# DMA and VectorE order at the two turns of each squared-ReLU MLP in a two-layer decoder kernel

**Trace summary.** One profiled execution on the slowest core, in us unless ns is written; L12 is line 12 of the kernel. 1 busy time (PEld: TensorE's weight loads), 2 busy tenths in 40 slices (PEclk: granted clock), 3 DMA queues, 4 the chain that ended last, 5 costly groups with the idle time before them and its releaser, 6 DMA issues. The chain is left out here.

```text
span 2332.7 us, 41472 instructions
## 1 busy us (share of the span) xinstructions
PE 2251.5 (97%) x16886; PEld 2149.1 (92%) x16886; DVE 1566.6 (67%) x2516; ACT 1072.2 (46%) x2058; POOL 498.0 (21%) x403
## 2 busy tenths in 40 slices
PE   8999999999999999999989999999999999999989
PEld 7989898888999999999989877869999999999988
DVE  6555555569765566888966666565855666798873
ACT  4233222245766664433423454254666664343435
POOL 1000000013222223114312011013122223123323
PEclk9999999999999999999999999999999999999999
DMA  4111121102233336656631312101233336665541
GB/s 130 37 51 57 51 70 40 43 23 65 93 100 103 111 111 238 231 190 204 206 127 48 100 28 53 37 10 46 92 103 101 111 105 217 225 224 182 201 154 75
DMA packets 220928, 256.28 MB, mean 110 GB/s; under 512 B 27687, under 2 KB 144340, under 8 KB 220708
## 3 DMA queue, kind: packets, MB, share of 16 engines
q1 hardware_dynamic: 220596, 253.61, 33.4%
q10 hardware_dynamic: 144, 0.02, 0.0%
HBM read 211.84 MB, written 46.93 MB: 111 GB/s over the span
## 5 line engine op out<-in xcount | busy, mean ns | idle before, releaser
L2762 PE MATMUL acc<-t_hi,w_hi 128*128 128x264 f32 x1568 | 448.5, 286 | 23.0 <-DVE w_lo L1670 23.0
L2764 PE MATMUL acc<-t_hi,w_lo 128*128 128x264 f32 x1568 | 448.7, 286 | 0.0
L2763 PE MATMUL acc<-t_lo,w_hi 128*128 128x264 f32 x1568 | 448.7, 286 | 0.0
L2762 PEld LDWEIGHTS acc<-t_hi,w_hi 128*128 128x128 f32 x1568 | 297.8, 190 | 26.4 <-DVE w_lo L1670 26.4
L2764 PEld LDWEIGHTS acc<-t_hi,w_lo 128*128 128x128 f32 x1568 | 296.5, 189 | 0.0
L2763 PEld LDWEIGHTS acc<-t_lo,w_hi 128*128 128x128 f32 x1568 | 296.4, 189 | 0.0
L2728 PE MATMUL acc<-x_lo,w_hi 128*128 128x264 f32 x896 | 254.6, 284 | 0.0
L2729 PE MATMUL acc<-x_hi,w_lo 128*128 128x264 f32 x896 | 254.5, 284 | 0.0
L2727 PE MATMUL acc<-x_hi,w_hi 128*128 128x264 f32 x896 | 254.4, 284 | 0.0
L2483 PE MATMUL acc<-x_hi,w_hi 128*128 128x352 f32 x576 | 193.1, 335 | 1.4 <-DVE pair L1955 1.4
L2727 PE MATMUL acc<-T_hi,w_hi 128*128 128x264 f32 x672 | 190.9, 284 | 0.2
(11 more groups left out here) (396 smaller groups left out, 5705.2 us busy)
## 6 DMA issues: line engine op xcount, KB each, us to landing
w_raw<-in_w_down SPq DMA_DIRECT2D x72, 512.0 KB, 5.0
w_raw_odd<-in_w_down SPq DMA_DIRECT2D x70, 512.0 KB, 4.9
b<-h_rows SPq DMA_DIRECT2D x42, 528.0 KB, 6.3
w_third<-in_w_down SPq DMA_DIRECT2D x34, 512.0 KB, 4.5
h_rows<-z_even SPq DMA_DIRECT2D x32, 528.0 KB, 2.7
w_raw<-in_w_up SPq DMA_DIRECT2D x32, 512.0 KB, 4.6
w_raw_odd<-in_w_up SPq DMA_DIRECT2D x32, 512.0 KB, 5.2
w_raw<-in_w_mlstm_in SPq DMA_DIRECT2D x24, 512.0 KB
```

Of the source, the lines that this page charges most:

```text
L2762: T.matmul(out[:, h], hi[:, c, rows], mh[:, c, v], start=(g == 0 and c == 0), stop=False)
L2763: T.matmul(out[:, h], hi[:, c, rows], ml[:, c, v], start=False, stop=False)
L2764: x = T.matmul(out[:, h], lo[:, c, rows], mh[:, c, v], start=False, stop=(g == KG - 1 and c == 1))
```

**Old kernel.**

- time, median of 3 runs: 2336.6 us (2334.8 to 2339.12)
- the profiled execution's own time: 2334.56 us
- its span: 2332.7 us
- TensorE matmul busy: 2251.5 us (97%)
- VectorE busy: 1566.6 us (67%)
- ScalarE busy: 1072.2 us (46%)
- GpSimd busy: 498.0 us (21%)
- DMA: 256.28 MB, mean 110 GB/s

**Task.**

```python
def sq_relu_mlp(x, w_up, w_down):
    h = jax.nn.relu(x @ w_up)
    return (h * h) @ w_down
...
        x = x + sq_relu_mlp(rmsnorm(x, norm_ffn[l]), w_up[l], w_down[l])
    return rmsnorm(x, final_norm), jnp.stack(Cs), jnp.stack(ns), jnp.stack(ms), win_k, win_v
```

**Modification.** Three orders change; no instruction is added or dropped. (1) At the turn from the up to the down product the queue issues all seven first h loads ahead of the weights of group 1 (before: three, then the weights of group 1, a fourth, the weights of group 2), and the store of the last pair of h comes after the weights of group 4 (before: ahead of those of group 3). (2) At the end of the down product VectorE no longer splits the tail slabs 50, 51 and 52 ahead of the last staged adds. (3) These splits come between the first row adds: in layer 0 after each of the first three, in layer 1 after the second, third and fourth.

```diff
@@ mlp_loads (SyncE) @@
-                load_h(0)
-                load_h(1)
-                load_h(2)
+                for q in range(KG):
+                    load_h(q)
                 load_w(1)
-                load_h(3)
                 load_w(2)
-                store_h(NF - 1)
                 for q in range(3, NW):
-                    if q + 1 < NG:
+                    if KG <= q + 1 < NG:
                         load_h(q + 1)
                     load_w(q)
+                    if q == 4:
+                        store_h(NF - 1)
                     if q == 4 * KG + 4:
                         load_tail_h()
@@ last_rows (VectorE, layer 0) @@
                     if n >= 4:
                         dve.wait_ge(row_taken, n + 1)
                         mark(x_final)
+                    if n < 2 * TAIL - 1:
+                        down_step(0, NG + 1 + n)
                     if 4 <= n < 8:
                         prepare(2, KV, k, n - 4)
@@ last_down (VectorE, layer 1) @@
                 for k in range(KD):
                     last_row(0, k)
+                    if 0 < k < 2 * TAIL:
+                        down_step(1, NG + k)
@@ mlp (VectorE) @@
-                for q in range(2, NW):
+                for q in range(2, NG + 1):
                     down_step(layer, q)
                 for n in range(len(ADDS[NPROD - 1])):
                     add_staged(layer, NPROD - 1, n)
                 (last_rows, last_down)[layer]()
```

**After the run.** Faster: a run takes 0.57% less time than it did.

The changed kernel took 2325.77 us (median of 6 runs, 2323.93 to 2330.0) against 2336.78 us before (6 runs, 2334.8 to 2339.12): a ratio of 0.9943, 95% interval 0.9927 to 0.9959, or 13.3 us less by the ratio (9.6 to 17.1). The profiled execution is the slowest of the six (2330.0 us, span 2328.2 us).

A forecast was written before the change was run, and what follows sets the result against it. TensorE is busy for 97% of the span, so time is won only where it idles at the turns and ends. Savings of 3 + 6.5 + 3 + 3 = 15.5 us give 2321 us, range 2314 to 2330.

The forecast's parts named there:

- The ends: Ends of the down products: row adds ahead of the splits save 3.0 us in layer 0, about 6.5 in layer 1.
- a wait costs more than its length: Slow clock behind TensorE's waits: 2.5 us more at the end of layer 1, about 2 us at each turn.
- The late store: At the turns, storing h behind group 4's weights saves 3.80 + 2 us and 3.6 + 2 us.
- The h loads ahead of group 1's weights: At the turns, GpSimd's sum comes some 5 us later, mostly slack: 1 to 3 us of new wait per layer.
- The rival in which the h loads eat all gains: Both turns: group 1's weights 12 us late, TensorE waits 8 us, half clock; about 2338 us; slower: 0.04.
- The two turns: Turns from up to down product, one per layer: each gives back about 3 us net.

**Why the prediction was right, and which of its terms was wrong.**

The kernel got faster by the order of VectorE's work at the two ends of the down products, and by that alone. With only that order changed it took 0.9946 of the time before (0.9933 to 0.996); with only the DMA queue's order changed 1.0 (0.999 to 1.001); with both 0.9943 (0.9927 to 0.9959). In the queue's order two effects cancel: the late store of the last pair of h wins about 6 us at each turn (the first five groups of a layer's down product), and the h loads ahead of group 1's weights lose about as much again.

- **The ends: right.** The prediction said 3 us in layer 0 and 6.5 us in layer 1, because the row adds no longer stand behind three splits of 1.22 us. The tail of layer 0 (the last matmuls of its down product) went from 49.30 to 46.30 us, that of layer 1 from 61.10 to 54.00 us: 3.0 and 7.1 us. That a wait costs more than its length was right too: in layer 1 the wait was 5.03 us, and the other 2 us came from matmuls no longer run at half clock behind it (granted clock 0.50, which is 1.2 GHz; after, 1.00 in the whole tail).
- **The late store: right.** The prediction took the waits of 3.80 and 3.6 us ahead of group 3 and about 2 us of slow clock behind each as the price of the store standing ahead of group 3's weights. With the store late and the h loads left in their old places the two turns shrank from 35.90 to 30.00 us and from 36.30 to 29.90 us, which is 5.9 and 6.4 us, and the kernel took 2316.06 us (0.9905, interval 0.9887 to 0.9924).
- **The h loads ahead of group 1's weights: right in kind, wrong in size.** The prediction put 1 to 3 us of new wait on this in each layer, with some slow clock, so that each turn would still give back about 3 us. The new wait was 4.7 us in layer 0 (0.67 to 5.33) and 4.6 us in layer 1 (0.37 to 5.00), and with the clock behind it the loads ahead cost 7.3 us (37.30 against 30.00) and 6.2 us (36.10 against 29.90). So the turns came out at +1.4 and -0.2 us instead of -3 each. With the queue's order alone, in another profile, the waits were 4.3 and 3.5 us and the turns 35.2 and 34.6 us (-0.7 and -1.7): less harm, but again not -3, and the kernel's time did not move.
- **What made that term too small.** GpSimd makes group 1's weights as a sum of two slabs, and ScalarE's high part and VectorE's split (the low part) follow on it. Against the start of the down product this sum came 7.0 us later in layer 0 (4.9 us behind it instead of 2.2 us ahead) and 6.1 us later in layer 1 (4.9 us behind instead of 1.2 us ahead), where the prediction said some 5. It called most of this slack. In the trace before, the time from the end of that sum to the start of ScalarE's high part was 3.9 us in layer 0 (898.03 to 901.93), but only 0.4 us in layer 1 (1959.93 to 1960.31). In layer 0 an effect came on top that was not in the prediction: so late, VectorE's split of group 1 falls together with GpSimd's sum for group 2 and takes 2.88 us instead of 1.22, 1.7 us more, on the path. In layer 1 this adds nothing: the split fell into that sum already before and took 3.43 us; now it starts 5.5 us later and takes 2.55 us, which makes the 4.6 us of new wait.
- **Order or bytes.** With the weights of group 1 moved up behind the third h load, and the other four right after them, the kernel took 2319.31 us (0.9912) and the waits at layer 0's turn fell from 5.33 us to 0.84 and 1.76 us. So it is the place in the queue that counts; in layer 0's trace the sum comes 8.0 us behind the issue of the weights after the change and 7.9 before it, so the delay is that of the issue. The rival in which the h loads eat all gains (12 us of delay, 8 us of wait at both turns, 2338 us) overstated the same mechanism: the issue was 6.1 us later in layer 0 and the waits about 5 us.
- **The sum.** Predicted 15.5 us; by the ratio it was 13.3 us (9.6 to 17.1), by the medians 11.0. The four stretches of the two traces give 8.9 us (3.0 + 7.1 - 1.4 + 0.2): the ends gave 0.6 us more than predicted, the turns about 7 us less. The two profiles as a whole are only 4.5 us apart; the one after is the slowest of six executions and ran slow at three places where the one before had a clock of 1.00 (mean granted clock 0.76 from 1096 to 1103 us and from 2250 to 2257 us, 0.60 from 2155.7 to 2160 us).
- **What was luck.** The two turns, 6 of the predicted 15.5 us, gave nothing, and yet the total came out near the forecast. VectorE's order alone measured 12.6 us by the ratio (9.4 to 15.7) where 9.5 were predicted, and its two tails were 10.2 us shorter than before; where the rest of it comes from is not shown, and it lies within the interval.

On the price of the overlap: the Trainium skill, page "SBUF — State Buffer", section "SBUF: two separate sides", says that VectorE and GpSimd take a shared pair of ports as an exclusive lock for a whole instruction, and that a VectorE instruction with two SBUF inputs needs it against a GpSimd instruction that reads SBUF. The trace agrees: in layer 0, after the change, the split (two SBUF inputs) started at 905.44 while GpSimd's sum ran from 904.88 to 907.23, and it ended at 908.32, which is 1.09 us behind that sum's end and about its own length of 1.22 us.

**What to carry to other kernels.**

In a DMA queue that issues in program order, a load that waits for an earlier landing holds back everything behind it; so when loads are moved ahead, price the ones that are pushed back by what the consumer's chain still has of slack, read step by step (landing, sum, high part, low part), and for each place apart (here 3.9 us in one layer, 0.4 us in the other), not by a guess that most of it is slack. Two reorderings in one queue can cancel, so time them apart: here, with VectorE's new order in both, the late store without the h loads ahead was some 9 us faster than with them (22.2 against 13.3 us by the ratios). When a VectorE instruction with two SBUF inputs moves on the critical path, look whether it lands in the time of a GpSimd instruction on SBUF: here that cost 1.7 us in layer 0.

**What the runs showed of the hardware.**

- The hold-up between VectorE and GpSimd goes both ways and depends on the operands. With the late store and the h loads in their old places, GpSimd's sum that started at 907.87, while a split ran to 908.49, took 2.89 us instead of 2.4. A VectorE add with one operand in PSUM was not held: in the trace before it started at 899.70, while GpSimd's sum ran from 899.61 to 902.03, and took 0.69 us.
- The same wait may or may not cost clock. In layer 1's fifth product TensorE waits 2.33 us before and after, at the same place of the program. The stretch right behind it, before (the value ahead of the DMA share and GB/s is the mean granted clock, 1.00, which is 2.4 GHz):

```profile
2157.40:2161.00 3.60, 3.56 (x29) 3.57 (x30) 3.60 (x4) 0.02 (x1) 0.00 (x0) 1.00 0.54 191
```

  and after, where the mean granted clock was 0.60 (most of the stretch at 1.2 GHz):

```profile
2155.70:2160.00 4.30, 4.30 (x23) 4.30 (x24) 4.30 (x4) 0.79 (x1) 0.00 (x0) 0.60 0.71 235
```

  The product took 1.5 us longer for it (45.2 against 43.7 us). The same wait of 2.33 us stands there in all six kernels. Behind it the clock was 1.00 in three profiles (before, the ends with the late store, group 1's weights moved up) and 0.60 to 0.65 in the other three (the whole change, and each of its two parts alone). What decides it was not tried; it makes differences of a microsecond or two between one profile and the next.
